# Per-head norms: mean squares spread by a block matrix, roots by Ln, Exp and one Newton step, and the loads reordered around them

## The chip, the cores and the metric

The kernel runs on all 8 cores of one Trainium2 chip. The time is device microseconds of the slowest core. No core talks to another: each has its own 128 prompt positions and its own 8 sample positions, and computes keys and values of the whole sequence for itself.

## The reference, cut to what matters

```python
h = rmsnorm(x, norm_g) * (1 + scale) + shift          # shift, scale, gate from silu(c) @ w_ada
p = split(h @ w_in)                                   # a_q a_k a_v a_z i_q i_k i_w b_q b_k b_v b_z g_a g_b
a_q, a_k, b_q, b_k = rmsnorm per head of 64           # QK-norm
# A: indexer scores, top-k of the admissible keys, attention over those (bias table by distance)
# B: sliding window of 128 with sinks, same bias table
y = x + gate * ((sigmoid(g_a) * (attn_a * silu(z_a)) @ w_oa + sigmoid(g_b) * (attn_b * silu(z_b)) @ w_ob) @ w_out)
def rmsnorm(x, g): return x * rsqrt(mean(x * x) + EPS) * g
```

The two kinds of `rmsnorm` are what the change rewrites: that of x over 1024 features, and that of the query and key heads over 64.

## The kernel before

Features lie on the 128 partitions and positions in the columns. Every engine's program is written out by hand, in order, and the engines meet at semaphores, so an instruction that waits holds up all that stands behind it on its engine. PE is TensorE, DVE VectorE, ACT ScalarE, POOL GpSimd; all DMAs are issued by SP, on one queue.

**The start.** x comes in five pieces (1224 columns: 1024 prompt, 64 sample, then the core's own 128 and 8). ACT squares each feature block, DVE adds the squares up in `XSQ`, PE reduces them over the partitions with a column of 1/1024 (line 422), DVE takes the root with an integer start value and three Newton steps on a small tile (`rsqrt`), PE spreads the result with transposes (line 505), ACT copies it to `RSTD` and DVE multiplies x by it. The bias table is made ahead of that from a one-hot matrix (line 405) and goes to DRAM (`bvd`).

**The jobs.** `JOBS` is the list of projections of h: PE does them in this order into banks 0 to 2, ACT evacuates each (`evacuate`), and the semaphores `job_pe` and `job_ev` count them. `LOADS` gives the weights and the buffer (slot) each goes to; a load waits until the last job on its slot's earlier weights is done. The weights `g0` to `g3` (2 MB each) serve the merge gates' jobs g 0 and 1, 2 and 3, 4 and 5, 6 and 7. While the jobs run, DVE searches the 256th largest indexer score by bisection (line 1166, 32 passes over 1024 scores), marks ties (lines 1196 to 1199) and makes the mask in `SC` (lines 1201, 1202).

**The head norms before.** Keys and queries are evacuated twice, as squares (`SQ`) and scaled (`RAW`). The jobs `stat` 0 and 1 form mean squares by 28 matmuls of two columns (line 561), DVE takes the 56 roots behind the search (`rsqrt`), the jobs `bck`, `bcs`, `bcq` spread them over the partitions by 56 small matmuls (line 450), ACT copies them to `RBC` and POOL multiplies `RAW` by `RBC` to give `KT`, `SKT`, `KBT`, `SKBT` and `QT`, counting in `norm_pool`. SP waits for `norm_pool` 7 before it loads the spread bias table `BTA` (4 MB), since `BTA` lies on `RAW`, `SQ` and `RBC`.

**The units.** Attention runs in 18 units: eight of B, SB, eight of A, SA. Of each, PE forms the scores (`products`), DVE adds bias and takes the minimum (line 1217), ACT the exponentials, PE transposes (line 652), ACT and DVE evacuate (DVE line 1228 for the upper half of an A unit), PE multiplies by the values (line 664). B units go in pairs behind the jobs g 2 to 7. POOL splits K and Q for A into high and low parts and then adds the mask to the eight heads of `BTA` (line 1013). The sample positions' top-k (144 of 576) is taken by `pick`: 18 rounds of a maximum of eight and a replacement (lines 1158, 1160) on 8 partitions; ten rounds stand ahead of the B units and two behind each pair. The result, `MASKS`, is used in unit SA only.

Of the kernel before, what the change touches and what calls it, by code (L numbers as in the profile page):

```python
# [15 lines left out]
I32 = mybir.dt.int32  # L16
# [38 lines left out]
         ("za", 4096, 3), ("zb", 4096, 0), ("g0", 4096, 1), ("g1", 4096, 2), ("g2", 4096, 0), ("g3", 4096, 1),  # L55
         ("split_keys", 0, 2), ("w_ob", 4096, 0), ("w_oa", 4096, 1)]
# [5 lines left out]
C_ID, C_HALF, C_MEAN, C_REP, CONST_W = 0, 128, 130, 131, 131 + SR  # L62


def build_program(nc, t):
    ctx = ExitStack()
    with ctx:
# [21 lines left out]
        def bank(b):  # L89
# [61 lines left out]
        SC = new("SC", [128, SEQ])  # L151
# [12 lines left out]
        NST = 56  # L164
        ST, RV, RY, RM = new("ST", [128, NST]), new("RV", [128, NST]), new("RY", [128, NST]), new("RM", [128, NST])
# [6 lines left out]
        GAMQ = new("GAMQ", [128, 2])  # L172
# [147 lines left out]
        def _(sp):  # L320
# [76 lines left out]
        def _(pe):  # L397
# [102 lines left out]
            def early():  # L500

                pe.wait_ge(S["rsqrt_done"], 1)
                for n in range(NTT):
                    r = min(128, TOK - 128 * n)
                    last = T.transpose(bank(n // 4)[:, 128 * (n % 4):128 * (n % 4) + r], RY[0:r, n:n + 1].broadcast_to([r, 128]), IDF[0:r, 0:r])
                    if n in (3, 7, NTT - 1):
                        last.then_inc(S["rms_bc"], 1)
# [5 lines left out]
                pe.wait_ge(S["rstd_act"], 3)  # L513
# [11 lines left out]
            def job(j):  # L525
# [23 lines left out]
                elif kind == "stat":  # L549

                    HALF = CONST[:, C_HALF:C_HALF + 2]
                    if j[1] == 0:
                        pe.wait_ge(S["job_ev"], JI[("bk",)] + 1)
                        tiles = [(2 * i, NK + 128 * i, 128) for i in range(8)]
                        tiles += [(16, NB, 128), (18, NB + 128, 128), (20, NKS, DEC), (22, NBS, DEC)]
                    else:
                        pe.wait_ge(S["job_ev"], JI[("q", 3)] + 1)
                        tiles = [(2 * b, NQ + OWNW * b, 128) for b in range(8)]
                        tiles += [(16 + 2 * b, NQ + OWNW * b + 128, QS) for b in range(8)]
                    for s, c0, r in tiles:  # L560
                        last = T.matmul(out[0:r, s:s + 2], SQ[:, c0:c0 + r], HALF, start=True, stop=True)
                elif kind == "bck":
                    pe.wait_ge(S["rsqrt_done"], 2)
# [457 lines left out]
        def _(dve):  # L1021
# [9 lines left out]
            def rsqrt(src, c0, n):  # L1031
# [5 lines left out]
                for n in range(3):  # L1037
# [3 lines left out]
                    if n < 2:  # L1041
                        link(last)
# [378 lines left out]
```

## Time and profile before

| what | value |
|---|---|
| three runs | 276.67, 276.89, 294.91 us; median 276.89 |
| profiled execution | 276.17 us |
| span of its slowest core (core 3) | 274.2 us |
| spans of the eight cores | 264.9 to 274.2 us |
| busy on core 3 | PE 246.3 us (90%), DVE 176.1 (64%), ACT 85.7 (31%), POOL 48.2 (18%) |
| read from HBM by core 3 | 54.37 MB |

The profiled execution took 2.0 us more than the span of its slowest core. The shares are averages over stages with different limits. Lines are those of the kernel before.

### The profile page before, as it was taken

Reading aid. Unit: us, or ns where it says so; the run is one execution under the profiler, and the core shown is the slowest. Engines: PE = TensorE matmul, PEld = TensorE weight load, DVE = VectorE, ACT = ScalarE, POOL = GpSimd, SP = SyncE. Lnnn points to the kernel's source line nnn. Section 1 sums busy time; section 2 is a strip of 40 time slices with the busy share of each in tenths; the row PEclk is TensorE's granted clock in tenths of the full one; section 3 lists DMA queues with packets and bytes.
Section 4 is the critical chain, followed back from the end, with each engine's and each line's share of the span. In section 5 each row is a group of like instructions: output and inputs, shape, how many; then the busy total and the mean of one; then the engine's idle time right before and its main releaser. Section 6 shows DMA issues by size and latency. Waiting matters only on the chain.

```text
span 274.2 us, 4978 instructions; the slowest of 8 cores (264.9 to 274.2 us)
## 1 busy us (share of the span) xinstructions
PE 246.3 (90%) x2041; PEld 200.2 (73%) x2041; DVE 176.1 (64%) x374; ACT 85.7 (31%) x179; POOL 48.2 (18%) x42
## 2 busy tenths in 40 slices
PE   1728969999999999999999999499959999999995
PEld 0128835654788777889999979388937785989995
DVE  1157476380436999999999999977967853224222
ACT  2464224050645311132211141468121753340000
POOL 0000000000015000000012081039999000002200
PEclk9999599999979999999999999989995899999999
DMA  6999999999977558176840987971658002920011
GB/s 126 293 316 346 332 313 353 345 303 347 322 205 221 198 196 306 41 268 165 278 175 5 261 292 198 243 232 39 270 163 294 0 4 76 437 103 0 1 43 41
DMA packets 10278, 55.86 MB, mean 204 GB/s; under 512 B 1376, under 2 KB 5408, under 8 KB 7312
## 3 DMA queue, kind: packets, MB, share of 16 engines
q1 hardware_dynamic: 10256, 55.55, 62.1%
q8 instruction: 16, 0.26, 0.4%
q14 instruction: 6, 0.05, 0.1%
HBM read 54.37 MB, written 1.18 MB: 203 GB/s over the span
## 4 chain that ended last, share of the span: by engine, by line
PE 51%; DVE 36%; DMA 6%; issue 3%; ACT 2%; SPq 1%; DVEq 0%; ACTq 0%
DVE TIE L1166 16%; PE PS L456 8%; PE PS L496 6%; DMA HT<-in_x_t 6%; PE PS L777 5%; PE PS L652 4%; PE PS L664 4%; DVE SCS L1160 3%; PE PS L481 3%; PE PS L704 3%; PE PS L435 3%; DVE M L1158 3%; PE PS L767 3%; DVE CUT L1173 2%; DVE FLIP L1172 2%
## 5 line engine op out<-in xcount | busy, mean ns | idle before, releaser
L456 PE MATMUL PS<-HT,WR 128*128 128x136 f32 (+2 forms) x544 | 67.7, 285 | 0.0
L456 PEld LDWEIGHTS PS<-HT,WR 128*128 128x128 f32 (+1 forms) x544 | 65.0, 191 | 2.2 <-issue 0.4
L1166 DVE TENSOR_SCALAR_CACHE_REDUCE TIE<-SC,CUT 128x1024 bf16<-128x1024 f32 x32 | 40.9, 1278 | 1.0
L456 PE MATMUL PS<-WR,HT 128*128 128x128 f32 (+4 forms) x176 | 25.0, 294 | 0.1
L456 PEld LDWEIGHTS PS<-WR,HT 128*128 128x128 f32 (+2 forms) x176 | 21.6, 177 | 3.4 <-ACT VA L844 0.4
L964 POOL TENSOR_TENSOR BTB<-BTB,PENB 128x2048 f32<-128x2048 f32 x1 | 4.6, 4570 | 81.1 <-DMA BTB<-bvd 81.1
L1013 POOL TENSOR_TENSOR BTA<-BTA,SC 128x1024 f32<-128x1024 f32 x8 | 18.8, 2375 | 0.1
L903 ACT ACTIVATE PB<-PB,NM 128x256 f32<-128x256 f32 (+3 forms) x18 | 14.4, 800 | 10.3 <-DVE NM L1217 10.2
L496 PE MATMUL PS<-HT,WR 128*128 128x362 f32 (+1 forms) x48 | 16.9, 490 | 0.0
L652 PE MATMUL PS<-CONST,PB 128*128 128x128 f32 (+2 forms) x87 | 13.9, 294 | 2.1 <-ACT PB L903 0.9
L807 ACT ACTIVATE HT<-HT,MOD,SCL 128x1024 f32<-128x1024 f32 (+3 forms) x16 | 9.0, 630 | 19.3 <-DVE SCL L1080 13.6
L777 PE MATMUL PS<-MRG,WOUT 128*128 128x136 f32 x128 | 15.0, 279 | 0.0
L777 PEld LDWEIGHTS PS<-MRG,WOUT 128*128 128x128 f32 x128 | 14.9, 190 | 0.0
L652 PEld LDWEIGHTS PS<-CONST,PB 128*128 128x128 f32 (+2 forms) x87 | 10.3, 150 | 6.3 <-issue 3.6
L411 PE MATMUL PS<-CONST 128*128 128x195 f32 x24 | 7.7, 505 | 7.1 <-DMA HT<-in_x_t 7.1
L1158 DVE MAX8 M<-SCS 8x8 f32<-8x576 f32 x18 | 13.5, 748 | 0.8 <-DVE SCS L1160 0.4
L1061 DVE TENSOR_TENSOR XSQ<-XSQ 128x1224 f32<-128x1224 f32 (+2 forms) x8 | 10.1, 1273 | 5.3 <-ACT XSQ L791 4.9
L1217 DVE CUSTOM_DVE_ANT_0 PB<-PS,BTA 128x1024 f32<-128x1024 f32 x8 | 9.8, 1224 | 5.8 <-PE PS L629 5.3
L1160 DVE MATCH_REPLACE8 SCS<-M,SCS 8x576 f32<-8x576 f32 x18 | 13.1, 730 | 0.0
L791 ACT ACTIVATE XSQ<-HT 128x1224 f32<-128x1224 f32 (+2 forms) x9 | 9.6, 1103 | 11.4 <-DMA HT<-in_x_t 11.0
L411 PEld LDWEIGHTS PS<-CONST 128*128 128x128 f32 x24 | 7.0, 314 | 7.8 <-issue 7.8
L496 PEld LDWEIGHTS PS<-HT,WR 128*128 128x128 f32 x48 | 8.8, 195 | 3.9 <-issue 0.3
(174 smaller groups left out, 373.1 us busy)
## 6 DMA issues: line engine op xcount, KB each, us to landing
WR<-in_ada SPq DMA_DIRECT2D x4, 2048.0 KB, 35.9
WR<-in_g SPq DMA_DIRECT2D x4, 2048.0 KB, 10.9
WR<-in_gate SPq DMA_DIRECT2D x2, 2048.0 KB, 23.7
BTA<-bvd SPq DMA_DIRECT2D x1, 4096.0 KB, 18.5
WOUT<-in_w_out SPq DMA_DIRECT2D x1, 4096.0 KB, 14.7
HT<-in_x_t SPq DMA_DIRECT2D x3, 1224.0 KB, 12.2
WR<-in_k_idx SPq DMA_DIRECT2D x2, 1032.0 KB, 30.6
WR<-in_aq SPq DMA_DIRECT2D x1, 2048.0 KB, 9.9
```

Of the source, the lines that this page charges most:

```text
L411: T.matmul(bank(2)[:, 0:CONST_W], IDF, CONST[:], start=True, stop=True)
L456: last = T.matmul(out, lhs(k), rhs(k), start=(k == 0), stop=(k == KD - 1))
L496: last = T.matmul(bank(BANK[JI[j]])[:, 0:j[2]], w[:, k, 0:128], HT[:, k, j[1]:j[1] + j[2]], start=(k == 0), stop=(k == KD - 1))
L652: last = T.transpose(tbanks(u)[0:m, b // 4, 128 * (b % 4):128 * (b % 4) + r], PB[u % 3][0:r, 128 * b:128 * b + m], IDF[0:r, 0:r])
L664: last = T.matmul(bank(PV_BANK[br == "A"])[half, 128 * block:128 * (block + 1)], (VA if br == "A" else VB)[:, b, half], p, start=(b == 0), ...
L777: last = T.matmul(bank(4 + j % 4)[:, 0:OWNW], WOUT[:, k, 128 * j:128 * (j + 1)], MRG[:, k, :], start=(k == 0), stop=(k == KD - 1))
L903: A.activation(PB[u % 3][0:r, 0:nk], PB[u % 3][0:r, 0:nk], ACT.Exp, scale=-1.0, bias=NM[0:r, u:u + 1], accum_out=DEN[0:r, u:u + 1]).then_i ...
L1013: P.tensor_tensor(BTA[:, h, :], BTA[:, h, :], SC[:], ALU.add).then_inc(S["bta_masked"], 1)
L1061: V.tensor_tensor(XSQ[:, 0, c], XSQ[:, 0, c], XSQ[:, sq_slot(k), c], ALU.add).then_inc(S["sq_sum"], 1)
L1158: V.max(M8[0:r, :], w).then_inc(S["sel_step"], 1)
L1160: V.match_replace(w, M8[0:r, :], w, TAKEN).then_inc(S["sel_step"], 1)
L1166: link(V.tensor_scalar(TIE[:], SC[:], cut, float(-KSEL), op, ALU.add, accum_out=OVER[:]))
```

## The change

The norms of x: `ONESX`, 128x128 of 1/1024, is multiplied with the summed squares, so that the mean square comes out on every partition; this in three parts of 408 columns. ACT makes y = exp(-0.5 ln(ms + eps)) and y squared, DVE one Newton step on it of two instructions. The factor -0.5 of the step is taken into the gains (`NGH`, `GAM`). The head norms go the same way with `ONESH`, which has two blocks of 1/64, in five pieces (`NORMS`) that stand behind the job z 3; DVE's steps stand behind the tie marks and ahead of the mask. The jobs `stat`, `bck`, `bcs` and `bcq` are gone. All of `pick` that stood ahead of the B units is moved: three rounds behind each of four pairs, one behind unit SB, one behind each of five A units. The job g 7 moves behind the last pair of B. In SP's queue the one-hot matrix goes behind the second piece of x, and the load of `g3` behind that of `BTA`, in another slot. ACT loads its tables at fixed places.

```diff
-         ("za", 4096, 3), ("zb", 4096, 0), ("g0", 4096, 1), ("g1", 4096, 2), ("g2", 4096, 0), ("g3", 4096, 1),
-         ("split_keys", 0, 2), ("w_ob", 4096, 0), ("w_oa", 4096, 1)]
+         ("za", 4096, 3), ("zb", 4096, 0), ("g0", 4096, 1), ("g1", 4096, 2), ("g2", 4096, 0), ("g3", 4096, 2),
+         ("split_keys", 0, 1), ("w_ob", 4096, 0), ("w_oa", 4096, 2)]
...
+        NORMS = ((1024, 512, 3), (1536, 512, 4), (2048, NRM_W - 2048, 5), (0, 512, 6), (512, 512, 7))
...
-            for i in range(LOAD["aq"], LOAD["split_keys"]):
+            for i in range(LOAD["aq"], LOAD["g3"]):
                 load(i)
 
-            sp.wait_ge(S["norm_pool"], 7)
+            sp.wait_ge(S["norm_pool"], len(NORMS))
             sp.dma_start(BTA[:], bass.AP(bvd.tensor, 0, [[1, 128], [BIAS_ALL, 8], [1, SEQ]])).then_inc(S["bta_in"], 16)
+            load(LOAD["g3"])
...
+            pe.wait_ge(S["ones_ready"], 1)
+            for i, c in enumerate(X_THIRDS):
+                pe.wait_ge(S["sq_sum"], KD - 1 + i)
+                T.matmul(bank(i)[:, 0:XN], ONESX[:], XSQ[:, 0, c], start=True, stop=True).then_inc(S["rms_pe"], 1)
...
+            def norms():
+
+                pe.wait_ge(S["job_ev"], JI[("q", 3)] + 1)
+                pe.wait_ge(S["acc_done"], 8)
+                for c0, n, b in NORMS:
+                    T.matmul(bank(b)[:, 0:n], ONESH[:], SQ[:, c0:c0 + n], start=True, stop=True).then_inc(S["ms_pe"], 1)
...
-                        pe.wait_ge(S["norm_pool"], 7)
+                        pe.wait_ge(S["norm_pool"], 3)
+                        pe.wait_ge(S["newton_m"], len(NORMS))
...
+            def root(y, y2, ms):
+
+                link(A.activation(y, ms, ACT.Ln, bias=EPSB[:]))
+                link(A.activation(y, y, ACT.Exp, scale=-0.5))
+                return A.activation(y2, y, ACT.Square)
...
-                if k == 1:
+                if k == 3:
                     for i in range(4):
                         act.wait_ge(S["bias_pe"], i + 1)
...
+                elif what == "norms":
+                    act.preload_act_table_set("natural_log_exp_and_others")
+                    for i, (c0, n, b) in enumerate(NORMS):
+                        act.wait_ge(S["ms_pe"], i + 1)
+                        root(RBC[:, c0:c0 + n], SQ[:, c0:c0 + n], bank(b)[:, 0:n]).then_inc(S["root_act"], 1)
...
+            for i, (c0, n, b) in enumerate(NORMS):
+                dve.wait_ge(S["root_act"], i + 1)
+                y2 = SQ[:, c0:c0 + n]
+                V.scalar_tensor_tensor(out=y2, in0=bank(b)[:, 0:n], scalar=EPS, in1=y2, op0=ALU.add, op1=ALU.mult).then_inc(S["newton_m"], 1)
+                dve.wait_ge(S["newton_m"], i + 1)
+                y = RBC[:, c0:c0 + n]
+                V.scalar_tensor_tensor(out=y, in0=y2, scalar=-3.0, in1=y, op0=ALU.add, op1=ALU.mult).then_inc(S["newton_y"], 1)
...
-            pick(SCS[:], QS, 10, 5)
...
-                pick(SCS[:], QS, (KSEL_S // 8 - 10) // 4, 2)
+                pick(SCS[:], QS, 3, 3)
...
+                if s <= UA + 5:
+                    pick(SCS[:], QS, 1, 1)
```

On SP, at the end of the weight loads, the row order of the kernel before is this (`WR` is the ring of weight buffers, its number the slot):

```order
L330 DMA WR2_71<-in_g1 128x4096
L330 DMA WR0_69<-in_g2 128x4096
L330 DMA WR1_70<-in_g3 128x4096
L374 DMA BTA_65<-bvd 128x8x1024
L330 DMA WR0_69<-in_w_ob 128x4096
```

and of the kernel after:

```order
L338 DMA WR2_71<-in_g1 128x4096
L338 DMA WR0_69<-in_g2 128x4096
L383 DMA BTA_65<-bvd 128x8x1024
L338 DMA WR2_71<-in_g3 128x4096
L338 DMA WR0_69<-in_w_ob 128x4096
```

The 2 MB of `g3` have moved from ahead of the 4 MB of `BTA` to behind them, and from slot 1 to slot 2.

On DVE, where the search ends, the kernel before has the last tie mark, the mask and then the picks of the sample positions:

```order
L1199 SCALAR_TENSOR_TENSOR TIE_86<-TIES_87,OVER_131,TIE_86 128x1024
L1201 SCALAR_TENSOR_TENSOR SC_107<-SC_107,CUT_130,TIE_86 128x1024
L1202 SCALAR_TENSOR_TENSOR SC_107<-SC_107,PEN_108 128x1024
L1154 UNCONDITIONAL_BRANCH
L1158 MAX M8_129<-SCS_109 8x8
```

and the kernel after has, behind the same tie mark, the Newton steps of five pieces (the last piece's two stand here), the mask, and a B unit at once:

```order
L1192 SCALAR_TENSOR_TENSOR SQ_63<-PS,SQ_63 128x512
L1195 SCALAR_TENSOR_TENSOR RBC_64<-SQ_63,RBC_64 128x512
L1196 SCALAR_TENSOR_TENSOR SC_107<-SC_107,CUT_131,TIE_86 128x1024
L1197 SCALAR_TENSOR_TENSOR SC_107<-SC_107,PEN_109 128x1024
L1256 TENSOR_SCALAR SD_137<-SMALL_115 128x9
L1212 ISA PB0_81,NM_134<-PS,BTB_111,SD_137 128x256
```

Ten Newton instructions have come in between the ties and the mask, and the ten rounds of picks behind the mask are gone.

In the A units DVE has in the kernel before

```order
L1217 ISA PB2_83,NM_133<-PS,BTA_65 128x1024
L1217 ISA NM_133 128x1
L1228 COPY PT1_55<-PS 128x512
L1217 ISA PB0_81,NM_133<-PS,BTA_65 128x1024
L1217 ISA NM_133 128x1
```

and in the kernel after

```order
L1212 ISA PB2_83,NM_134<-PS,BTA_65 128x1024
L1212 ISA NM_134 128x1
L1223 COPY PT1_55<-PS 128x512
L1144 UNCONDITIONAL_BRANCH
L1148 MAX M8_130<-SCS_110 8x8
L1150 MATCH_REPLACE SCS_110<-M8_130,SCS_110 8x576
L1152 ISA
L1144 REGISTER_ALU
L1144 COMPARE_AND_BRANCH
L1212 ISA PB0_81,NM_134<-PS,BTA_65 128x1024
```

One round of picks, with the loop around it, now stands between one A unit and the next, five times.

## Rows read from the trace of the kernel before

**Rows 1.** The list of cores: span, mean granted clock.

```profile
core 0: 264.9 us, clock 0.981
...
core 3: 274.2 us, clock 0.956
```

**Rows 2.** The start, core 3: start us, us, engine, line, operation, out<-in, count [idle before <-releaser].

```profile
6.00 5.93 PE L405 MATMUL PS<-ONEH,RELB 32*16 32x512 f32 x8 [6.00 <-DMA ONEH<-in_onehot]
...
20.21 6.11 DVE L1061 TENSOR_TENSOR XSQ<-XSQ 128x1224 f32<-128x1224 f32 x5 [0.74 <-ACT XSQ L791]
...
38.30 1.08 PE L481 MATMUL PS<-HT,WR 128*64 128x512 f32 x4 [2.08 <-DVE HT L1091]
```

**Rows 3.** Timeline of PE, core 3, from the last attention scores on.

```profile
118.16 2.72 PE L561 MATMUL PS<-CONST,SQ 128*128 128x2 f32 x24
...
135.74 2.32 PE L561 MATMUL PS<-CONST,SQ 128*128 128x2 f32 x32
...
156.72 7.72 PE L450 MATMUL PS<-CONST,RY 128*64 128x128 f32 x112
...
175.15 1.10 PE L625 MATMUL PS<-KBT,QT 64*128 64x256 f32 x4 [2.27 <-DVE NM L1217]
...
185.40 3.87 PE L456 MATMUL PS<-HT,WR 128*128 128x136 f32 x32
```

**Rows 4.** Timeline of DVE, core 3.

```profile
145.28 0.19 DVE L1034 TENSOR_SCALAR RV<-ST 128x56 f32<-128x56 f32 x1
...
157.39 0.74 DVE L1158 MAX8 M<-SCS 8x8 f32<-8x576 f32 x1
...
174.61 0.48 DVE L1217 CUSTOM_DVE_ANT_0 PB<-PS,BTB,SD 128x256 f32<-128x256 f32 x1
...
203.01 2.38 DVE L1277 TENSOR_TENSOR DEN<-DEN,ES 128x8 f32<-128x8 f32 x1
...
207.77 0.69 DVE L1242 TENSOR_TENSOR ZT<-ZT,PS 128x512 f32<-128x512 f32 x1
```

**Rows 5.** Timeline of ACT, core 3.

```profile
157.86 0.60 ACT L866 ACTIVATE RBC<-PS 128x512 f32<-128x512 f32 x1 [0.64 <-PE PS L450]
...
175.20 1.28 ACT L903 ACT_TABLE_LOAD   x1 [6.42 <-DVE NM L1217]
```

**Rows 6.** Timeline of POOL, core 3.

```profile
158.53 2.53 POOL L974 TENSOR_TENSOR KT<-RAW,RBC 128x512 f32<-128x512 f32 x2 [7.12 <-ACT RBC L866]
...
193.55 18.76 POOL L1013 TENSOR_TENSOR BTA<-BTA,SC 128x1024 f32<-128x1024 f32 x8
```

**Rows 7.** SP's DMA issues on core 3.

```profile
124.81 32.33 SPq L330 DMA_DIRECT2D WR<-in_g  x4
165.77 0.38 SPq L374 DMA_DIRECT2D BTA<-bvd  x1
```

**Rows 8.** DMA issues by line: KB each, us from issue to landing.

```profile
WR<-in_g SPq DMA_DIRECT2D x4, 2048.0 KB, 10.9
...
BTA<-bvd SPq DMA_DIRECT2D x1, 4096.0 KB, 18.5
...
bvd<-BVS SPq DMA_DIRECT2D x1, 108.4 KB, 40.6
```

**Rows 9.** PE's granted clock (third from last column) by stretch, core 3.

```profile
210.00:212.00 2.00, 2.00 (x6) 1.07 (x5) 0.93 (x3) 0.00 (x0) 2.00 (x1) 0.50 0.77 215
```

**Rows 10.** Core 0: DVE's timeline, and a piece of its chain.

```profile
191.53 0.64 DVE L1268 TENSOR_SCALAR MASKS<-SCS 8x576 bf16<-8x576 f32 x1 [0.29 <-DVE SCS L1160]
...
198.97 0.15 DVE L1277 TENSOR_TENSOR DEN<-DEN,ES 128x8 f32<-128x8 f32 x1
...
203.46 1.22 DVE L1217 CUSTOM_DVE_ANT_0 PB<-PS,BTA 128x1024 f32<-128x1024 f32 x1
...
205.75 0.69 DVE L1228 COPY PT<-PS 128x512 f32<-128x512 f32 x1
...
219.70 0.97 PE PS L635 x2
```

More of the change, by code:

```diff
@@ L150, in build_program @@
         BVS = at("BVS", [16, BIAS_ALL], F32, G0)
-        SC = new("SC", [128, SEQ])
+        S0 = area(4 * SEQ)
+        SC = at("SC", [128, SEQ], F32, S0)
+        ONESX = at("ONESX", [128, 128], F32, S0)
         E0 = area(4 * SEQ)
@@ L212, in build_program @@
         JOBS += [("v", 7), ("gateT",), ("v", 8), ("bk",)]
-        JOBS += [("q", 0), ("stat", 0)] + [("q", i) for i in range(1, 4)] + [("z", 0), ("stat", 1)] + [("z", i) for i in range(1, 4)]
-        JOBS += [("g", 0), ("g", 1), ("bck", 0), ("bck", 1), ("bcs",)] + [("bcq", i) for i in range(4)]
-        JOBS += [("g", i) for i in range(2, 8)]
+        JOBS += [("q", i) for i in range(4)] + [("z", i) for i in range(4)]
+        JOBS += [("g", i) for i in range(8)]
         NJ = len(JOBS)
@@ L232, in build_program @@
                 STEPS += [("score", 6), ("score", 7)]
+            if j == ("z", 3):
+                STEPS.append(("norms", None))
             if j[0] == "g" and j[1] >= 2:
@@ L500, in early @@
             def early():
[L502 to L507, printed above, removed]
                 pe.wait_ge(S["c_ready"], 1)
@@ L548, in job @@
                     last = pair_of_blocks(out, chunk(load_of(j)), 2 * (j[1] % 2))
[L549 to L563, printed above, removed]
-                    for i in range(4):
-                        s = 2 * (4 * j[1] + i)
-                        last = spread_heads(out[:, 128 * i:128 * (i + 1)], RY, 128, s)
-                elif kind == "bcs":
-                    for s, c0, r in ((20, 0, DEC), (16, DEC, 128), (18, DEC + 128, 128), (22, DEC + 256, DEC)):
-                        last = spread_heads(out[:, c0:c0 + r], RY, r, s)
-                elif kind == "bcq":
-                    pe.wait_ge(S["rsqrt_done"], 2)
-                    for b in range(2):
-                        s = 2 * (2 * j[1] + b)
-                        spread_heads(out[:, OWNW * b:OWNW * b + 128], RY, 128, 24 + s)
-                        last = spread_heads(out[:, OWNW * b + 128:OWNW * (b + 1)], RY, QS, 40 + s)
                 elif kind == "gate":
@@ L730, in _ @@
             products(USB)
-            wait_transposed(USB - 1)
+            job(("g", 7))
+            values(USB - 1)
             pe.wait_ge(S["split_hi"], 3)
@@ L796, in _ @@
                         A.activation(BVS[:, 512 * i:512 * i + n], bank(4 + i)[0:16, 0:n], ACT.Copy, scale=-1.0).then_inc(S["bias_ev"], 1)
-            for i in range(3):
-                act.wait_ge(S["rms_bc"], i + 1)
-                n = min(512, TOK - 512 * i)
-                A.activation(RSTD[:, 512 * i:512 * i + n], bank(i)[:, 0:n], ACT.Copy).then_inc(S["rstd_act"], 1)
+            act.wait_ge(S["ones_ready"], 1)
+            for i, c in enumerate(X_THIRDS):
+                act.wait_ge(S["rms_pe"], i + 1)
+                root(RSTD[:, c], XSQ[:, 2, c], bank(i)[:, 0:XN]).then_inc(S["rstd_act"], 1)
             for k in H_ACT:
@@ L1045, in _, with newton @@
-            V.memset(ST[:], 1.0)
-            link(V.memset(CSIL[:], 0.0))
-            V.memset(bank(3)[:, 0:NTT], 1.0).then_inc(S["st_one"], 1)
+            def newton(y, y2, ms):
+                link(V.scalar_tensor_tensor(out=y2, in0=ms, scalar=EPS, in1=y2, op0=ALU.add, op1=ALU.mult))
+                return V.scalar_tensor_tensor(out=y, in0=y2, scalar=-3.0, in1=y, op0=ALU.add, op1=ALU.mult)
+            V.memset(EPSB[:], EPS)
+            V.memset(CSIL[:], 0.0)
+            V.memset(ONESX[:], 1.0 / D)
```

140 lines of the change are left out of this document (61 added, 79 removed).

## The prediction

> **What bounds the kernel now.** I read the list of cores first, then the chain that ended last, then the timeline of each engine around the edits, and the SP queue and the DMA landings last. The list [rows 1] shows core 3 at 274.2 us and core 0 at 264.9 with the same program. Core 3's profiled execution took 276.17 us, 1.97 above its span and 0.7 below the median of 276.89, so a sum in core 3's times plus 2.0 is a time. From 118 us on PE has no gap until the first B units: the two `stat` jobs [rows 3] lie in this run of work, and the spreading of the roots too. DVE is the other half: its search ends at 145.28 [rows 4], the root and the mask take it to 157.39, ten rounds of picks to 174.61. There PE waits for it, 2.27 us in the row [rows 3]. Later DVE's sum of denominators takes 2.38 us on core 3 and 0.15 on core 0 [rows 4, 10]; on core 3 POOL's mask additions fill that stretch, 18.76 us for eight [rows 6], and the stretch after it ran at a granted clock of 0.50 [rows 9], the 1.2 GHz level. That is most of the difference between the two cores. At the end PE alone counts: on core 0 unit SA's products start at 219.70 [rows 10], 45.2 us before its end.
>
> **The start: -0.6 us.** The ten spreading transposes, the ten small matmuls and twelve tiny DVE steps go. In their place stand, for each of three parts, a matmul of 408 columns, three activations of about 0.5 us (0.60 for 512 columns [rows 5]) that wait for each other, some 1.65 us, and on DVE two steps and the product, 0.55 each by 0.69 for 512 columns [rows 4], 1.75 together. ACT sets the pace: the third part is ready about 6.7 us behind the first part's squares. But the one-hot matrix now lands behind two pieces of x, at some 14.5 instead of 6.0 us; the bias products take 5.93 us [rows 2], ACT evacuates them at 20.9 and squares x's fifth block only then, and DVE's last addition, which ends at 26.3 [rows 2], comes 1.8 us later. Laid end to end, x is normalised at 34.7 us, modulated at 37.5, and PE starts at 37.65 instead of 38.30 [rows 2]. Bounds: -2 us if the one-hot matrix lands sooner; +3 us if PE, idle for 4 us ahead of this start, finds its clock at 0.50 for the first block.
>
> **The jobs: PE gains, but that is not the path.** The `stat` jobs give back 2.72 + 2.32 = 5.04 us and the spreading 7.72 [rows 3]. The five matmuls with the block matrix cost at most 0.86 us each (4 passes of 512 columns at 2.4 GHz; the bias products, at the lower level, took 5.93 for 1734 columns [rows 2]), 4.3 us. All times from here on are core 3's without the start's gain. The job z 3 ends at 144.4, the norms' matmuls at 148.7, the jobs g 0 to 2 at 159.8.
>
> **The roots.** ACT loads its table, 1.28 us [rows 5], and does five pieces of three activations, 1.9 us each, from 146.6 to 156.1. The same 1.28 us go from ahead of the first exponential. Section "What ACT_TABLE_LOAD costs" of the Trainium skill's page "ScalarE: Activation LUTs" counts 2.66 us for a switch, drain included; here the exponential follows the 1.28 us at once, and even the page's price would end the roots at 157.5, ahead of the last use below, so the sum stays.
>
> **The Newton steps and POOL.** DVE loses the root of 56 columns (3.3 us from 145.28 on). The ties take 6.35 us as now, to 151.65. Ten steps at 0.69 are 6.9 us: 158.6 if nothing interferes, and the mask's two instructions (2.6) end at 161.2 instead of 157.39. But POOL multiplies piece by piece at the same time, 1.27 us per 512 columns [rows 6], 6.9 us in all, and each second Newton step reads two SBUF tiles, as the sum of denominators did that took 2.38 us instead of 0.15 beside POOL [rows 4, 10]. Taken as one after the other: 153.1 (first piece) + 6.9 + four steps (2.6) + one mask instruction (1.3) gives `norm_pool` 5 at 163.9. Undisturbed it would be 160.2; with both mask instructions ahead, 165.2. I take 164, nearest to the disturbed row. Section "SBUF: two separate sides" of the Trainium skill's page "SBUF — State Buffer" has DVE operations with two SBUF inputs and POOL lock each other out for whole instructions; by it the 160.2 below falls away. The picks' rows beside POOL show no such delay, so moving them is free of it.
>
> **The queue: the new wait.** `BTA` is issued at 164 instead of 165.77 [rows 7]. It took 18.5 us to land and a load of g weights 10.9 [rows 8]. Before, `g3` was issued last of its four, at about 156.8 [rows 7], and needed at 191. Now it stands behind `BTA`. That one queue delivers in order is seen in `bvd`: 108 KB took 40.6 us to land behind the weights [rows 8]. So `g3` lands when `BTA` has (182.5) plus its 2 MB at some 310 GB/s, 6.6 us: 189.1. PE wants it much sooner: behind g 2 come a pair's products, g 3, and so on at 3.87 us a job [rows 3] and some 2 us a pair; with DVE's B units starting at 164 and 5.2 us of picks between them, PE is through with pair 3 at 178.7. So PE stands still for 10 us ahead of job g 6, with the SP queue, not DVE, as the last thing.
>
> **From there to the end.** g 6, the last pair, SB's products and g 7 take 3.7 + 1.3 + 0.5 + 3.7 = 9.2 us. After the 3.3 us wait on core 3 the clock was at 0.50 until 214.5 [rows 9]; of 9 us at half clock I charge 3. On core 0 it is 5.95 us from there to DVE's second A unit at 203.46 [rows 10]; I add 1.0, since SB's picks (1.7) and the denominators beside POOL's additions come just ahead. Then the A units. DVE per unit: 1.2 and a copy of 0.61 [rows 10], which with PE's 3.1 left it idle. A round of picks is 17.2/10 = 1.7 us [rows 4], 1.95 with its loop. To the end of the sixth unit: six of 1.2, four copies (2.4), five rounds (9.75) and the 0.64 of `MASKS` [rows 10] are 20.0 us; before, SA's products followed in 219.70 - 203.46 = 16.2. So DVE bounds here and 3.8 us are lost: 17.2 us of picks left the way to the B units, and five rounds come back here. Sum: 189.1 + 9.2 + 3.0 + 6.95 + 20.0 + 45.2 - 0.6 = 272.9 for core 3. Cores that start 1 to 3 us later than core 3 no longer differ by luck at the denominators, so the slowest is about 0.6 above: 273.5, and with 2.0 outside the span **275.5 us**, against 276.89.
>
> **Rivals.** (1) DVE and POOL hardly disturb each other in the norms, and the clock recovers at once: `BTA` at 160.2 (-3.8) and half of the 3 us: 275.5 - 5.3 = 270.2, faster. For it: ACT's roots are ready in time; against it the 2.38 us row. (2) `g3` does not wait behind `BTA`, but shares the engines with it, and lands at about 181. Then g 7 ends near 190, the A units start at 197 and run with POOL's additions close ahead: 197 + 20 + 45.2 + 2 = 264. Against it the 40.6 us. (3) Slower: the clock in the A units. With DVE as the bound PE is idle up to 1.7 us in every second unit. If that keeps it at 0.50, its 5.9 us per two units become 9 to 11 against DVE's 7.5; over four pairs +8 us: 283.5. It decides from the point where such gaps lower the clock; against it, core 0, whose PE also waited in its A units, had a mean of 0.981 [rows 1]. (4) The start is lost: all cores begin with the clock at 0.50: +3 us, 278.5. (5) The steps don't do what they say, since DVE's picks stay on the path: in the B units 5.2 us of picks against 5.7 of PE per pair leave DVE just inside, so I give that nothing of its own.
>
> **How the numbers follow.** Forecast 0.50, rival 1 0.20, rival 2 0.08, rival 3 0.12, rival 4 0.10. A measurement here tells 2%, 5.5 us, from no change: below 271.4 is faster, above 282.4 slower. Rivals 1 and 2 are faster, and the forecast's lower edge adds a little: 0.31. Rival 3 and some upper edge: 0.14. The rest, 0.55, is within 2%. The range takes rival 1 and 4 with their bounds (-2 at the start, +1.3 at `BTA`, +1.5 of clock) and part of rival 3: 266 to 282.
>
> **What would show it.** In the profile after: `BTA`'s issue at 162 to 165 us; PE idle for about 10 us ahead of the first matmul of job g 6, released by the load of `g3`; that load landing 24 us or more behind `BTA`'s issue; POOL's products and the second Newton steps stretched beyond 0.69 us; in the A units DVE without idle time until `MASKS`, 20 us from its second unit to SA's products. It is wrong if PE finds `g3` there, or if the norms end at 160.

## The result and the profile after

The changed kernel takes **280.4 us** (median of 10 runs, 279.8 to 291.7). Against the kernel before on the same chip the ratio is **1.026, 95% interval 1.021 to 1.031**: slower. The forecast was 275.5 us, a gain of 0.5%. The time lies inside the range, but on the other side of before. In some executions of either kernel one die runs at a lower granted clock; the ratios leave these out, which is why they do not follow from the medians.

The profiled execution of after took 280.02 us, and its slowest core is core 4. The list of cores first:

```profile
core 0: 272.5 us, clock 0.969
...
core 4: 278.2 us, clock 0.957
```

Before, the cores lay between 264.9 and 274.2 [rows 1] with a median of 268.7; now the median is 277.5. So the slowest core lost 4.0 us and the median core 8.9. The slowest core of before, on which I built the sum, was a poor stand-in for the others.

The timeline of PE at the start of core 4:

```profile
16.18 5.93 PE L415 MATMUL PS<-ONEH,RELB 32*16 32x512 f32 x8 [16.18 <-DMA ONEH<-in_onehot]
...
28.96 2.29 PE L429 MATMUL PS<-XSQ,ONESX 128*128 128x408 f32 x6 [1.41 <-DVE XSQ L1054]
31.19 1.95 PE L440 MATMUL PS<-WR,CSIL 128*32 128x128 f32 x64
37.30 0.48 PE L450 MATMUL PS<-CONST,MROW 128*128 128x128 f32 x1 [4.16 <-DVE MROW L1060]
39.85 1.98 PE L486 MATMUL PS<-HT,WR 128*64 128x512 f32 x4 [2.07 <-DVE HT L1081]
```

The one-hot matrix lands at 16.18 us, and the first index matmul comes at 39.85 instead of 38.30 and takes 1.98 us instead of 1.08 [rows 2]. The bias products that need this matrix hold ACT up: it takes them out from 18.07 us on, with waits between, and comes to x's fifth block only then:

```profile
22.38 2.32 ACT L789 ACTIVATE XSQ<-HT 128x1224 f32<-128x1224 f32 x2
```

So DVE's last addition of squares ends at 29.80 us, where it ended at 26.32 before [rows 2] and was forecast 1.8 us later, at 28.1. The granted clock (third from last) tells why the index matmuls are long:

```profile
34.00:36.00 2.00, 0.00 (x0) 0.00 (x0) 1.90 (x5) 0.98 (x2) 0.00 (x0) 1.00 1.02 361
...
38.00:40.00 2.00, 0.15 (x2) 0.18 (x4) 1.95 (x6) 0.00 (x0) 0.00 (x0) 0.50 1.01 313
```

All eight cores take these four matmuls in 1.97 us; before, five of eight took 1.08. The search, whose end was at 145.28 on core 3, ends at 149.43 (148.98 + 0.45, the first line). Behind it DVE does the ties and the Newton steps:

```profile
148.98 0.45 DVE L1163 SCALAR_TENSOR_TENSOR CUT<-FLIP,CUT 128x1 int32<-128x1 int32 x1
...
155.41 0.69 DVE L1192 SCALAR_TENSOR_TENSOR SQ<-PS,SQ 128x512 f32<-128x512 f32 x1
156.14 0.69 DVE L1195 SCALAR_TENSOR_TENSOR RBC<-SQ,RBC 128x512 f32<-128x512 f32 x1
...
159.05 1.77 DVE L1195 SCALAR_TENSOR_TENSOR RBC<-SQ,RBC 128x448 f32<-128x448 f32 x1
...
163.25 1.29 DVE L1195 SCALAR_TENSOR_TENSOR RBC<-SQ,RBC 128x512 f32<-128x512 f32 x1
...
165.78 2.19 DVE L1197 SCALAR_TENSOR_TENSOR SC<-SC,PEN 128x1024 f32<-128x1024 f32 x1
```

Only the first `L1195` runs without POOL's products beside it. The DMA issues, and the chain that ended last, at the place where g 6 waits:

```profile
125.65 22.57 SPq L338 DMA_DIRECT2D WR<-in_g  x3
166.92 0.38 SPq L383 DMA_DIRECT2D BTA<-bvd  x1
168.00 0.33 SPq L338 DMA_DIRECT2D WR<-in_g  x1
```

```profile
164.07 3.92 PE PS L461 x32
168.00 25.18 DMA WR<-in_g
193.19 0.14 issue
193.32 5.96 PE PS L461 x32
```

`BTA` goes out 17.5 us behind the end of the search, and the last g weights land 26.3 us after that; a load of this size takes 10.9 [rows 8]. PE stands still for 7.6 us ahead of g 6, and g 6 takes 5.96 us where a warm job takes 3.87 [rows 3]. Then DVE's timeline up to its second A unit:

```profile
203.26 1.95 DVE L1267 TENSOR_TENSOR SD<-NM,SMALL 64x1 f32<-64x1 f32 x1 [0.29 <-DVE SCS L1150]
205.13 2.39 DVE L1270 TENSOR_TENSOR DEN<-DEN,ES 128x8 f32<-128x8 f32 x1
...
211.28 1.23 DVE L1212 CUSTOM_DVE_ANT_0 PB<-PS,BTA 128x1024 f32<-128x1024 f32 x1
```

The sum of denominators took 2.38 us on three cores before and 0.15 on five [rows 4, 10]; now it takes 2.4 on seven of eight. Last PE in the A units:

```profile
216.43 1.06 PE L630 MATMUL PS<-CONST,PB 128*128 128x128 f32 x8 [2.65 <-DVE PT L1223]
...
221.18 3.56 PE L642 MATMUL PS<-PT,VA 128*64 128x128 f32 x32
...
232.99 1.04 PE L613 MATMUL PS<-SKT,QTS 64*32 64x512 f32 x2
```

PE waits for DVE's copy, the clock falls once (3.56 us instead of 1.97), and SA's products come 21.7 us behind the second A unit, 45.2 ahead of the end as before [rows 10]. Cores 0, 3, 5 and 7, where these products keep their 1.97 us, take 21.4 all the same; the four where they are longer take 21.7 to 22.1.

### The profile page after: what moved, and what is told of

It is laid out like the page before. It is cut to its first block, busy times and chain, and to the rows that moved or that the text cites. A ratio compares the mean times of both kernels' runs of the same rounds, so it can differ in the third digit from the quotient of the medians.

```text
span 278.2 us, 4625 instructions; the slowest of 8 cores (272.5 to 278.2 us)
## 1 busy us (share of the span) xinstructions
PE 233.5 (84%) x1853; PEld 186.3 (67%) x1853; DVE 181.6 (65%) x372; ACT 97.1 (35%) x192; POOL 49.1 (18%) x41
## 4 chain that ended last, share of the span: by engine, by line
PE 45%; DVE 34%; DMA 13%; issue 4%; ACT 1%; SPq 1%; DVEq 0%; ACTq 0%
DVE TIE L1156 15%; DMA WR<-in_g 9%; PE PS L461 6%; PE PS L501 6%; PE PS L759 5%; DMA ONEH<-in_onehot 4%; PE PS L642 4%; PE PS L486 3%; PE PS L682 3%; PE PS L749 3%; DVE CUT L1163 2%; PE PS L630 2%; PE PS L415 2%; PE PS L440 2%; PE PS L494 2%
## 5 line engine op out<-in xcount | busy, mean ns | idle before, releaser
L461 PE MATMUL PS<-HT,WR 128*128 128x136 f32 (+2 forms) x544 | 68.6, 288 | 7.6 <-DMA WR<-in_g 7.6
L461 PEld LDWEIGHTS PS<-HT,WR 128*128 128x128 f32 (+1 forms) x544 | 66.0, 193 | 10.8 <-issue 9.0
L461 PEld LDWEIGHTS PS<-WR,HT 128*128 128x128 f32 (+2 forms) x176 | 21.6, 177 | 3.5 <-ACT VA L844 0.4
L630 PE MATMUL PS<-CONST,PB 128*128 128x128 f32 (+2 forms) x87 | 12.6, 275 | 8.3 <-DVE PT L1223 4.7
L415 PE MATMUL PS<-ONEH,RELB 32*16 32x512 f32 (+1 forms) x8 | 5.9, 919 | 16.2 <-DMA ONEH<-in_onehot 16.2
L501 PE MATMUL PS<-HT,WR 128*128 128x362 f32 (+1 forms) x48 | 17.8, 509 | 0.0
L630 PEld LDWEIGHTS PS<-CONST,PB 128*128 128x128 f32 (+2 forms) x87 | 9.2, 140 | 12.4 <-issue 11.7
L805 ACT ACTIVATE HT<-HT,MOD,SCL 128x1024 f32<-128x1024 f32 (+3 forms) x16 | 9.0, 630 | 21.6 <-DVE SCL L1070 15.5
L1054 DVE TENSOR_TENSOR XSQ<-XSQ 128x1224 f32<-128x1224 f32 (+1 forms) x9 | 10.2, 1149 | 9.2 <-ACT XSQ L789 8.8
L415 PEld LDWEIGHTS PS<-ONEH,RELB 32*16 32x16 f32 x8 | 1.0, 134 | 20.4 <-DMA RELB<-in_rel_bias 16.1
L789 ACT ACTIVATE XSQ<-HT 128x1224 f32<-128x1224 f32 (+1 forms) x10 | 9.6, 1009 | 9.1 <-DMA HT<-in_x_t 8.4
L1014 POOL TENSOR_TENSOR MRG<-OTM,OB 128x136 f32<-128x136 f32 x8 | 3.8, 471 | 50.0 <-DVE OTM L1297 50.0
## 6 DMA issues: line engine op xcount, KB each, us to landing
WR<-in_g SPq DMA_DIRECT2D x4, 2048.0 KB, 10.9
```

The source lines that it names most:

```text
L415: T.matmul(bank(4 + i)[0:16, 0:n], RELB[:], ONEH[:, 512 * i:512 * i + n], start=True, stop=True).then_inc(S["bias_pe"], 1)
L461: last = T.matmul(out, lhs(k), rhs(k), start=(k == 0), stop=(k == KD - 1))
L501: last = T.matmul(bank(BANK[JI[j]])[:, 0:j[2]], w[:, k, 0:128], HT[:, k, j[1]:j[1] + j[2]], start=(k == 0), stop=(k == KD - 1))
L630: last = T.transpose(tbanks(u)[0:m, b // 4, 128 * (b % 4):128 * (b % 4) + r], PB[u % 3][0:r, 128 * b:128 * b + m], IDF[0:r, 0:r])
L1054: V.tensor_tensor(XSQ[:, 0, c], XSQ[:, 0, c], XSQ[:, sq_slot(k), c], ALU.add).then_inc(S["sq_sum"], 1)
```

## The experiments

All milestones in one table, each the median of the eight cores in the profiled execution, us: first index matmul, end of the search, first B unit, second A unit, SA's products, end of the span, and the ratio to before with its interval (e10_before_pause is told below).

| kernel | index | search | B | A | SA | span | ratio |
|---|---|---|---|---|---|---|---|
| before | 38.5 | 145.3 | 174.4 | 206.1 | 222.2 | 268.7 | 1 |
| after | 39.6 | 148.7 | 167.4 | 209.8 | 231.4 | 277.5 | 1.026 [1.021, 1.031] |
| e1_start | 36.3 | 145.7 | 164.4 | 207.4 | 229.3 | 274.5 | 1.010 [1.001, 1.020] |
| e2_busy | 39.8 | 147.3 | 166.0 | 207.7 | 229.1 | 275.8 | none |
| e3_queue | 38.9 | 147.7 | 166.4 | 201.0 | 222.4 | 269.1 | 0.993 [0.988, 0.998] |
| e4_picks | 39.4 | 148.3 | 167.0 | 210.5 | 226.7 | 272.5 | 1.012 [0.998, 1.026] |
| e5_start_queue | 36.7 | 146.2 | 164.8 | 199.1 | 220.5 | 266.5 | 0.987 [0.983, 0.992] |
| e6_start_queue_busy | 36.6 | 145.7 | 164.4 | 198.8 | 220.2 | 266.2 | 0.987 [0.982, 0.992] |
| e7_queue_picks | 39.1 | 148.4 | 167.1 | 212.5 | 230.1 | 275.5 | 1.021 [1.015, 1.026] |
| e8_pool_later | 36.5 | 145.5 | 165.6 | 200.6 | 222.5 | 267.8 | 0.994 [0.989, 0.998] |
| e9_pause_picks | 36.3 | 145.8 | 164.5 | 197.7 | 219.4 | 264.6 | **0.973** [0.970, 0.977] |
| e11_norms_old_picks | 36.5 | 146.0 | 181.7 | 215.4 | 231.5 | 276.9 | 1.025 [1.021, 1.028] |
| e12_before_queue | 38.5 | 146.4 | 175.2 | 213.7 | 229.8 | 276.7 | 1.033 [1.028, 1.038] |

**e1_start**: the start as before, all else as after.

```diff
+ sp.dma_start(RELB[:], ...); sp.dma_start(ONEH[:], ...)   # ahead of SMALL and x
- if i == 1: sp.dma_start(RELB[:], ...); sp.dma_start(ONEH[:], ...)
- if k == 3:      # ACT's copies of the bias products
+ if k == 1:
```

> Only the order at the start goes back: the two bias tables are loaded ahead of x again, and ACT copies the bias products out behind its second block of squares. In the trace after, the one-hot matrix landed at 16.18 us, ACT was at its fifth block at 22.38 and the first index matmul came at 39.85, 1.55 later than before, with the clock at 0.50, so that the first index job ended 3.5 later. Theory A (this start is where the forecast was lost): first index matmul at 36 to 38 us, search end 3 to 4 us sooner than 149.4, time 276.5 to 277.5. Theory B (the clock at 0.50 in the first block comes from PE's 4 us without work ahead of it, whatever the order): first index matmul 1 to 2 us sooner but still at 0.50, time 278.5 to 279.5. If x, behind the tables, arrives as much later as the tables came sooner, the time stays at 280.4.

PE's start on its slowest core:

```profile
4.60 5.93 PE L414 MATMUL PS<-ONEH,RELB 32*16 32x512 f32 x8 [4.60 <-DMA ONEH<-in_onehot]
...
36.69 1.87 PE L485 MATMUL PS<-HT,WR 128*64 128x512 f32 x4 [2.08 <-DVE HT L1080]
```

The index matmul comes 3.3 us sooner, the search ends 3.0 sooner, and 1.5% is won back, as theory A had it; theory B was right that the clock stays at 0.50. Against before, with the tables ahead of x in both, this leaves the new roots: 2.2 us sooner (36.3 against 38.5), but at a granted clock of 0.50, and the search ends no sooner (145.7, 145.3). PE's wait ahead of the first transpose is 4.2 us in after, 1.7 to 3.5 here and 0.4 before: after it the first index matmuls were slow on all eight cores in after and here, and on three of eight before.

**e2_busy**: dummy matmuls in PE's gap.

```diff
  ada(0)
+ for _ in range(14): T.matmul(bank(7)[:, 0:CONST_W], IDF, CONST[:], start=True, stop=True)
  mod_columns(0)
```

> The kernel after with 14 dummy matmuls of 192 columns, whose result nobody reads, between the first modulation matmuls and the first transpose, in PE's 4.16 us without work. It leaves out nothing. Theory B (the cold clock is half of the start's loss): granted clock 1.00 at the first index matmul, the first index job ends about 2 us sooner than 45.34, time about 278.5. Theory A alone (lateness of the roots, not the clock): the first index matmul stays at 39.85 and the time stays within 0.5 of 280.4. If the dummies run at the lower level themselves and last beyond 37.3, slower by up to 2 us.

The first index matmuls, core 0 and then core 7, the slowest:

```profile
39.99 1.08 PE L486 MATMUL PS<-HT,WR 128*64 128x512 f32 x4 [2.07 <-DVE HT L1083]
...
40.17 1.89 PE L486 MATMUL PS<-HT,WR 128*64 128x512 f32 x4 [2.08 <-DVE HT L1083]
```

Six cores took 1.08 us and one 1.27, and the median search end is 1.4 us sooner than after's. Core 7 did not, ended at 278.8, and the one comparable time, 280.55 us, is after's. So theory B holds for six cores and not for the time; one execution is all there is to say that the one cold core sets it.

**e3_queue**: the g weights ahead of `BTA`.

```diff
- ("g3", 4096, 2), ("split_keys", 0, 1), ("w_ob", 4096, 0), ("w_oa", 4096, 2)
+ ("g3", 4096, 1), ("split_keys", 0, 2), ("w_ob", 4096, 0), ("w_oa", 4096, 1)
- for i in range(LOAD["aq"], LOAD["g3"]): load(i)
+ for i in range(LOAD["aq"], LOAD["split_keys"]): load(i)
  ... BTA ...
- load(LOAD["g3"])
```

> The last piece of g weights is loaded ahead of BTA again, into the buffer that g0 leaves, as before. Theory (the new wait at job g 6 is the queue's): the piece lands near 165 us, the 7.6 us of PE ahead of g 6 go, and with them the clock at 0.50 until 197, 2 us of g 6. BTA is issued at 167 and lands near 186 to 190 instead of 186. Then DVE's first A unit comes at 200 instead of 207.7, close behind POOL's first additions, and the time is 271 to 273. Rival: the A units then run beside POOL's additions and wait for them one by one (2.3 us each), and the wait only moves: 277 to 279.

SP's issues, then PE around g 5 and g 6, core 1:

```profile
124.47 34.17 SPq L338 DMA_DIRECT2D WR<-in_g  x4
165.73 0.38 SPq L383 DMA_DIRECT2D BTA<-bvd  x1
```

```profile
177.66 0.41 PE L629 MATMUL PS<-CONST,PB 128*128 128x128 f32 x2 [2.13 <-ACT PTB L881]
177.90 5.54 PE L460 MATMUL PS<-HT,WR 128*128 128x136 f32 x32
...
185.26 3.87 PE L460 MATMUL PS<-HT,WR 128*128 128x136 f32 x32
```

No wait for g weights is left on any core; g 6 starts at 185.26 where it started at 193.32. The second A unit comes 8.8 us sooner, and 3.2% is won against after: one load behind another cost more than all that the change lost. The rival, waits for POOL's additions, did not come.

**e4_picks**: all picks out of the A units, `MASKS` behind them.

```diff
- pick(SCS[:], QS, 3, 3)                  # behind each pair of B units
+ pick(SCS[:], QS, *((3, 3), (3, 3), (3, 3), (8, 4))[n])
- if s <= UA + 5: pick(SCS[:], QS, 1, 1)   # in the A units
```

> The picks' rounds alone move: 3, 3, 3 and 8 behind the B units' pairs, one behind unit SB, none in the A units; MASKS right behind them. The 5 rounds that leave the A units lie in DVE's 7.4 us of waiting for g 6. Theory (DVE bounds the A units by its picks): from the second A unit to SA's products 16.2 to 17.5 us instead of 21.7, the clock does not fall there, time 275.5 to 276.5. Rival (PE or ACT would need as long without the picks, since POOL's additions and the clock set the pace): less than 2 us, 279 to 280.

PE, core 6:

```profile
192.99 5.62 PE L461 MATMUL PS<-HT,WR 128*128 128x136 f32 x32 [6.97 <-DMA WR<-in_g]
...
227.18 1.04 PE L613 MATMUL PS<-SKT,QTS 64*32 64x512 f32 x2
```

From the second A unit to SA's products it is 16.2 us instead of 21.6: so DVE's five rounds, with `MASKS` behind them, do bound the A units, by 5.4 us. In their new place they lie in the wait for g 6 and move the second A unit by only 0.7; part of that is a gift, since the sum of denominators now comes as POOL's last addition ends and takes 0.15 us on all eight cores, where it took 2.4 on seven. With a ratio of 1.012 the kernel stands at about 277, a little above what the theory had.

**e5_start_queue**: both mends.

> Both mends together: the tables ahead of x with ACT's copies behind the second block, and the last g weights ahead of BTA. Measured alone they gave 277.1 to 277.5 and 272.5 us against 280.4. Theory (two separate losses, in series on the path): they add, 272.5 - 3.1 = 269.4 us; the first index matmul at 36.3, no wait for g weights, BTA landed soon enough for each A unit. Rival (the gain of the start is taken up later by a wait for BTA or POOL's additions, since the queue runs by the DMA's time and not by PE's): 271.5 to 272.5.

269.55 us, measured on another chip than the two mends alone. In the table's median spans the start alone gives 3.0 us against after, the queue alone 8.4 and both 11.0: they add, to half a microsecond. The ratios to before are too coarse to say so: 0.978 would follow from those of the two alone, and 0.987 was measured.

**e6_start_queue_busy**: six of the dummies in e5_start_queue.

> The kernel with both mends and 6 dummy matmuls of 192 columns ahead of the first transpose, where PE has 1.7 us without work. With 14 of them, six of eight cores took their first index matmul at the higher clock (1.08 us instead of 1.98 for four), two did not, and the slowest core was one of those two. Theory (clock): where the clock stays up the first index job ends 2 us sooner, and if all eight cores keep it, 267.5 us; if one core falls, the same as the kernel without dummies, 269.4.

269.5 us. PE's gap, which I had at 1.7 us, was 0.8 to 3.6 in e5_start_queue and is 0.5 to 1.3 here. Two cores took the first index matmuls in 1.08 us, three in 1.5, three in 1.8 or more. It gains nothing that can be measured.

**e7_queue_picks**: the edits of e3_queue and e4_picks together.

> The queue mended and the picks out of the A units (3, 3, 3, 8 behind the B pairs, one behind unit SB). Alone they gave 272.5 and about 276 us. Theory (the picks' move gained only since DVE waited 7.4 us for g 6 anyway, and with the queue mended DVE has no such wait): the first A unit comes 8 to 9 us later than 196.8, the A units run in 16.2 instead of 21.4, and the time is 275 to 276, worse than the queue's mend alone. Rival (the two losses are separate and add): 272.5 - 4.5 = 268.

278.5 us, 6 us worse than e3_queue alone and 2.5 above what I had expected. The eight rounds now lie where DVE has nothing else to wait for: the second A unit comes 11.5 us later than in e3_queue, the A units shrink by only 3.8 (17.6 against 21.4). I had left out what PE's waits do: on core 0 it stands still for 6.5 and 3.5 us ahead of the A units, the granted clock is 0.50 from 204 to 214 us, and the second A unit comes 5.9 us behind the first instead of 4.2. The picks' move paid in e4_picks only out of the queue's wait.

**e8_pool_later**: POOL's products wait for all five Newton pieces.

```diff
- pool.wait_ge(S["newton_y"], 1)
+ pool.wait_ge(S["newton_y"], len(NORMS))
```

> On top of the kernel with both mends, POOL's products of the keys and queries begin only behind the fifth Newton step instead of behind the first. It measures the disputed price of DVE and POOL beside each other: with POOL's products beside them, the Newton steps with two SBUF inputs took 1.02, 1.78, 1.15 and 1.27 us and the first, without, 0.69. Theory (the neighbour stretches them): all five at 0.69 or less, the Newton steps 2.5 us shorter, the two mask instructions behind them longer than 1.27 and 2.19; the queries are ready at 166 to 168 relative to a search end of 147.7, about as the masks, so the time stays within 1 us of 269.4. Rival (they are long for another reason, the buffers or the clock of the engines): 1.0 to 1.8 us as before, and the time 3 to 5 us longer, since POOL then runs 6 us late.

DVE's timeline, core 2:

```profile
156.33 0.62 DVE L1193 SCALAR_TENSOR_TENSOR RBC<-SQ,RBC 128x448 f32<-128x448 f32 x1
...
158.91 0.69 DVE L1193 SCALAR_TENSOR_TENSOR RBC<-SQ,RBC 128x512 f32<-128x512 f32 x1
...
160.84 1.23 DVE L1195 SCALAR_TENSOR_TENSOR SC<-SC,PEN 128x1024 f32<-128x1024 f32 x1
...
167.06 0.48 DVE L1210 CUSTOM_DVE_ANT_0 PB<-PS,BTB,SD 128x256 f32<-128x256 f32 x1 [4.39 <-PE PS L601]
```

All five second steps take 0.62 to 0.69 us: POOL beside them cost 2.5 us, and 0.9 in the last mask instruction. Now POOL pays (its first product takes 1.29 us for 64 columns), the queries come late, DVE waits 4.4 us and the B units start 0.7 later, though the search ended 0.6 sooner. As a price the theory holds; against my expectation the time rose by 1.6 us.

**e9_pause_picks**: on e5_start_queue, POOL stops behind its first addition to `BTA`, and one round of picks moves to behind unit SB.

```diff
  for i in range(8):
+     if i == 1: pool.wait_ge(S["rdx_ready"], 1)
      P.tensor_tensor(BTA[:, h, :], BTA[:, h, :], SC[:], ALU.add)
- pick(SCS[:], QS, 1, 1)      # behind unit SB; and UA + 5 -> UA + 4
+ pick(SCS[:], QS, 2, 2)
```

> On the kernel with both mends: POOL waits behind its first addition of the mask to BTA until DVE has the reciprocals of the denominators, and one round of picks moves from the A units to behind unit SB. Theory (DVE's small sums with two SBUF inputs wait for the end of POOL's running addition): the three sums that took 1.54, 0.17 and 2.39 us take 0.2 each, which pays for the moved round; the first A unit stays at about 194.5, the A units with four rounds take 20.4 instead of 21.4, and the time is 268 to 268.8. Rival (the sums are slow by themselves, or the A units then wait for POOL's later additions): 269.5 or above.

DVE's sums in e5_start_queue, core 3, and then in e9_pause_picks, core 5:

```profile
189.61 1.52 DVE L1261 TENSOR_TENSOR SD<-NM,SMALL 128x8 f32<-128x8 f32 x1 [0.29 <-DVE SCS L1148]
...
193.38 2.40 DVE L1268 TENSOR_TENSOR DEN<-DEN,ES 128x8 f32<-128x8 f32 x1
```

```profile
188.67 0.17 DVE L1263 TENSOR_TENSOR SD<-NM,SMALL 128x8 f32<-128x8 f32 x1 [0.29 <-DVE SCS L1150]
...
192.76 0.17 DVE L1270 TENSOR_TENSOR DEN<-DEN,ES 128x8 f32<-128x8 f32 x1
```

POOL in e9_pause_picks, core 5:

```profile
185.53 2.36 POOL L1010 TENSOR_TENSOR BTA<-BTA,SC 128x1024 f32<-128x1024 f32 x1
193.25 16.29 POOL L1010 TENSOR_TENSOR BTA<-BTA,SC 128x1024 f32<-128x1024 f32 x7 [5.36 <-DVE RDEN L1231]
```

The sums are short. POOL's stop of 5.4 us costs nothing that the rows show: behind it no instruction of DVE waits for POOL on any core. 267.4 us, the fastest kernel here: 2.7% below before, 5% below after. The gain is that DVE reaches the A units 1.4 us sooner, with one round more done. The expected 20.4 in the A units did not come, it stayed at 21.7: with the last round gone DVE waits for PE's scores there (0.46 and 2.42 us on core 5), and on five cores PE's clock fell once, which is the smaller part, as the three others took 21.5. How the 1.4% against e5_start_queue divides between the stop and the moved round is not shown, as both were changed at once.

**e10_before_pause**: the same stop alone in the kernel before.

> The kernel before with POOL's pause alone: its second addition of the mask waits for the reciprocals of the denominators. In the profiled execution of before the sum of denominators took 0.15 us on five cores and 2.38 on three, and two of these three had A units 1.3 us longer. Theory: 0.15 on all cores and the first sum at 0.2 or less too, the slowest core 1.5 to 2.5 us sooner, time 272 to 273 against about 274.5. Rival (the difference between cores comes from the start alone): no change, 274.5.

Its ratio is 0.993 [0.988, 0.997], 272.3 us against 274.4 for before in the same rounds. On core 3 the sum reads:

```profile
201.90 0.17 DVE L1279 TENSOR_TENSOR DEN<-DEN,ES 128x8 f32<-128x8 f32 x1
```

It is 0.17 on all of cores 0 to 5, and 2.1 us went, as the theory had it.

**e11_norms_old_picks**: e5_start_queue with before's picks (ten rounds ahead of the B units, two behind each pair).

> The kernel with both mends, but the picks where they were before: ten rounds ahead of the B units, two behind each pair, MASKS behind them. It asks what the new norms bring without the move of the picks. From the end of the search to the first B unit DVE needs 18.7 us with the new norms and would have 11.9 with the old ones without picks, so 6.8 more; with ten rounds 35.8 instead of 29.1. Theory (DVE bounds this stretch in both, so the norms cost it time, and only the picks' move hides that): B units at 182, A units in 16.2, SA's products at 227 to 229, time 275 to 277.5, slower than both 269.5 and before. Rival (PE's saved 8.5 us count): at or below 272.

PE, core 4:

```profile
182.58 1.62 PE L601 MATMUL PS<-KBT,QT 64*128 64x256 f32 x4 [17.64 <-DVE NM L1210]
```

281.3 us, 11.7 above e5_start_queue (3.8% by the ratios). The norms bring DVE 7 us later to the B units (181.7, before 174.4), and PE's saved work turns into a wait of 17.6 us, behind which a job takes 6.5 us instead of 3.9. The move of the picks is what makes this change worth trying. I had expected 275 to 277.5; SA's products come at 231.5 instead of 227 to 229.

**e12_before_queue**: the reverse of e3_queue's edit in the kernel before.

> The kernel before with one thing of the change alone: the last piece of g weights is loaded behind BTA, into the other buffer. Theory (the load costs only as far as PE asks sooner than 25 us behind BTA's issue): it lands at about 191 us on core 3 and PE, held back by DVE's ten rounds of picks, asks at 188 to 191, so PE waits 0 to 3 us and the time is 274.5 to 277. Rival (the order costs its 7.6 us whatever stands around it): 280 or above.

PE at g 6 on core 0 and on core 1:

```profile
189.16 3.94 PE L457 MATMUL PS<-HT,WR 128*128 128x136 f32 x32 [1.28 <-DMA WR<-in_g]
...
195.56 5.61 PE L457 MATMUL PS<-HT,WR 128*128 128x136 f32 x32 [3.94 <-DMA WR<-in_g]
```

The waits are what my theory had, 0.9 to 4.2 us by core. The time is what the rival had: 283.3 us, 8.9 above before. Cores 0 and 6, which waited under 1.3 us, kept their clock and ended at 266.6; a core that waited 3.9 took 1.7 more for g 6 and needed 20.8 us from g 6 to the second A unit where core 0 needed 16.0. Of these 4.8 us the sum of denominators is 2.2: it took 2.38 on core 1 and 0.15 on core 0. Core 5 shows the wait without it: 4.15 us of wait, 1.6 more for g 6, 17.6 us to the second A unit, and its end at 275.2. So the order of the loads costs 8.9 us of time where no core waits more than 4.2 for it: the lower clock and a late sum of denominators come on top. That the waits differ among cores by the start alone (first index matmul at 36.7 on cores 0 and 6, 37.7 to 39.4 on the others) is seen in the rows; I made no test of it.

## Why the prediction missed, step by step

The sum was made for core 3 of before; here it is beside core 4 of after, the slowest.

| step | forecast | measured |
|---|---|---|
| start, to the end of the search | -0.6 | **+4.1** |
| end of the search to `BTA`'s issue | 18.7 | 17.5 |
| `BTA`'s issue to the last g weights and g 6 | 25.1 | 26.4 |
| g 6 to the second A unit | 19.2 | 18.0 |
| second A unit to SA's products | 20.0 | **21.7** |
| SA's products to the end | 45.2 | 45.2 |

The differences sum to 5.3 us, and 4.7 of them are the first line.

**The start failed.** "PE starts at 37.65 instead of 38.30" was wrong in size and sign. It was 39.85. The term that was too small is the 1.8 us by which the late one-hot matrix was to delay DVE's last addition: the matrix landed at 16.2 where I had put 14.5, and the addition ended 3.5 us later. From there to the normalised x it took 7.2 us instead of 6.6. The other 2.5 us lie between the index matmul and the end of the search, where what I kept as a bound, the clock at 0.50 for the first block, came on all eight cores; the first index job took 5.4 us instead of 3.5. e1_start gives the price of the loads' order, 3.3 us of the index matmul and 3.0 of the search, with the clock still at 0.50; e2_busy gives that of the clock, 1.4 of the search in the median of the cores. So rival 4, to which I gave 0.10, had the smaller of the two causes: its clock came, its 3 us and its 278.5 are near the measured 280.4 by luck. In before, where PE waited 0.4 us there, five of eight cores started warm; behind 4.2 us in after and 1.7 to 3.5 in e1_start none did. A plan that opens such a gap should take the lower clock as its value and not as its bound.

**The queue was right.** PE idle ahead of g 6, released by the load, was the first thing to look for and it is there. e3_queue confirms it and rival 2 falls: the load landed at 193.2, not near 181. The 7.6 us of waiting instead of 10 hide a second error: PE needed 17.6 us from the first B unit to the end of pair 3 and not 14.7, which would have counted had the load been in time.

**The Newton steps were right to 1.2 us**: 164 in core 3's times against 162.8 in the same (145.28 + 17.5). e8_pool_later shows 2.5 us of them to be POOL's. By section "SBUF: two separate sides" of the Trainium skill's page "SBUF — State Buffer", of a DVE operation with two SBUF inputs and a POOL operation that reads SBUF the one that starts first holds their shared port for its whole instruction, and the other waits. The trace agrees for the Newton steps and for the sums (2.40 us beside a POOL addition of 2.34, 0.17 without). It agrees for before too, where the same sum took 0.15 on five cores with POOL's additions running: there it begins just as one addition ends and the next begins (on core 0 at 198.97, the addition ending at 199.03; on core 7, where it took 2.38, at 201.53 with the addition ending at 201.58). What decides which of the two goes first is not shown.

**The A units were right in kind and 1.7 too small.** e4_picks shows DVE as the bound. Of the missing part 1.4 us is on every core and has nothing to do with the clock: on core 0 DVE ends its share 19.6 us behind its second unit, close to the forecast 20.0, but then a copy and PE's eight transposes (1.06 us) stand ahead of SA's products, which I had put right behind. The remaining 0.3 is the piece of rival 3 that came: the clock fell once on four of eight cores.

**The comparison was off too.** I added 0.6 for "the slowest core". The ratio of 1.026 puts before at 273.4 us beside the 280.4, and in the rounds of the experiments it took 273.1 to 274.4, not 276.9; its slowest core owes part of its 274.2 to the late sum of denominators that e10_before_pause takes away. Against 274 even my own 275.5 was no gain: 4.9 us of the distance between -0.5% and +2.6% are the sum's, 3.5 the comparison's.

The edit itself isn't bad: with the loads in their old order it is 1.3% faster than before (e5_start_queue), and with POOL's stop and one round of picks moved 2.7% (e9_pause_picks).

## What to carry to other kernels

When a change lets an engine arrive sooner, list every load that it will ask for and where each now stands in its queue: here one 2 MB load behind a 4 MB one cost 8 us, and in the kernel before 9, though no core waited more than 4.2 us for it. A gap on PE is to be priced with the lower clock behind it, on the slowest core, since that one sets the time. Take the median core beside the slowest one before a sum is laid on either.

## What the runs showed of the hardware

- A DVE sum over 8 columns costs 0.15 to 0.17 us alone and up to 2.4 beside POOL's additions of 2.34 us each. With POOL stopped for 5.4 us all three sums ahead of its second addition took 0.15 to 0.17.
- The clock does not follow from the length of the last wait alone. A wait of 2.13 us ahead of job g 5 was followed by a job of 3.87 us in after and of 5.54 in e3_queue. In e2_busy the same dummies and the same wait of 2.07 left six cores with 1.08 us for the first index matmuls and one with 1.89.
- The bias products took 5.93 us at 4.60, 6.00 and 16.18 us alike, with the granted clock shown as 1.00 in before and after, where the prediction took them as work at the lower level. The four index matmuls of 512 columns took 1.08 us at 1.00 and 1.98 at 0.50.
